# Both last weight units of four row products multiplied together, left columns first, and a new order of the instruction streams

## The chip, the cores and the metric

The kernel runs on eight NeuronCores of one Trainium2 chip. Each core computes 128 rows of the result from inputs that it reads itself; nothing passes between cores. The metric is the device time of the slowest core in microseconds, as the median over runs.

## The reference

One encoder layer on two sequences of 512 tokens (width 1024), then a final norm. Cut to what matters:

```
u = rms_norm(x);  q, k, v, z, xbc, dt, gate = split(u @ w_in)
y_attn = windowed_gqa(q, k, v, sink) @ w_br_attn          # units "wa" below
y_ssm  = rms_norm(ssd(conv(xbc), dt) * silu(z)) @ w_br_ssm # units "wb"
x += (sig(g0) * y_attn + sig(g1) * y_ssm) @ w_out          # units "wo"
qc = rms_norm(x) @ w_q_cross                               # units "wq"
x += softmax(qc k_mem^T) v_mem @ w_o_cross                 # units "wc"
x += (silu(h @ w_gate) * (h @ w_up)) @ w_down              # units "gu", "down"
y  = rms_norm(x)
```

Four times a [128 x 1024] activation is multiplied by a [1024 x 1024] weight: w_br_attn, w_out, w_q_cross and w_o_cross.

## The kernel before, in words

All weights are cut into units of 1 MB ([128 x 2048] float32), listed by `unit_order` in the order of their use. SyncE loads a unit into one of 5 raw slots (later up to 14), and each load waits until the slot's last unit has been used (semaphore `w_used`, one count per unit, in order). To keep float32 precision, every unit is split: `Weights.high` on ScalarE (L342) rounds it to fp32r into one of three `w_hi` buffers, `Weights.low` on VectorE (L348) writes the difference over the raw copy. `high` of unit u waits until unit u-3 has been used, as there are three buffers (`NR_HI`). `product` (L366, L369, L370) then issues three matmuls: high by high, high by low, low by high.

`rows_of` multiplies one unit of a row product: two 128-row pieces of the weight, each by the left 512 and the right 512 columns, that is four products or 12 matmuls of 512 columns. The left columns gather in one PSUM bank, the right ones in the next. Four units make a row product. Only in the fourth are the left columns done first, after which `half_done` is signalled, and then the right ones; the other three go piece by piece. `attention_branch`, `out_product`, `cross_query` and `cross_out` are the four callers. `cross_out` reads `o_hi`, `o_lo`, and its result is added to `resid` (`add_cross`, L2272), scaled (`scale_resid`, L2280) and turned by TensorE transposes (L614) for the feed-forward part. `w.wait` before a unit waits for that unit's `low`.

The streams of the five engines and the queue of SyncE's transfers are each written out by hand, as flat lists of calls at the end of `tensor_program`, `scalar_program`, `vector_program`, `gpsimd_program` and `sync_program`. Every engine takes its list strictly in order; a waiting call holds all those behind it.

The state-space part works in four groups g. `project` (six tiles per group), `read_tile` (ScalarE copies from PSUM), `pad` (GpSimd, L1853), `convolve` (VectorE, four L2065 instructions), `silu` (ScalarE, L1302), `conv_turn` (TensorE, L724). In each group the running sums are needed by all partitions: `store_sums` writes them to DRAM once, `load_sums(g)` reads two rows of 512 KB back, `shift(g)` (GpSimd, L1862) and `log_decay(g)` (VectorE, L2083) use them, `decayed` (L2093), `diagonal` (L700), `finish_y` (L2118) and `gate_y` (L2125, L2129) follow, and `turn_y` (L614).

Of the kernel before, what the change touches and what calls it, by code (L numbers as in the profile page):

```python
# [381 lines left out]
def sync_program(sp, m, sem, landed, x_landed, dram):  # L382
# [90 lines left out]
    tokens(0)  # L473
    load_identity()
    tokens(1)
    first_half()
    tokens(2)
    load_token_gain()
    tokens(3)
    unit("x", 0, 0)  # L480
    load_constants()
    load_rows()
    load_step_weights()
    load_taps()
    unit("x", 0, 1)
    unit("q", 0, 1)
    unit("q", 0, 0)
    unit("q", 1, 1)
    unit("q", 1, 0)
    unit("bc", 0)  # L490
    unit("z", 0, 0)
    load_reach()
    unit("x", 1, 0)
    unit("z", 0, 1)
    unit("x", 1, 1)
    unit("bc", 1)
    store_sums()
    load_sums(0)
    unit("z", 1, 0)
    unit("x", 2, 0)  # L500
    unit("z", 1, 1)
    load_sums(1)
    unit("wb", 0, 0)
    unit("wb", 0, 1)
    load_branch_gain()
# [3 lines left out]
    unit("x", 3, 0)  # L509
    unit("z", 2, 1)  # L510
    unit("wb", 1, 0)
    load_sums(2)
    unit("wb", 1, 1)
    unit("x", 3, 1)
    unit("bc", 3)
    unit("z", 3, 0)
    unit("z", 3, 1)
    unit("k")
    unit("wb", 2, 0)
    unit("wb", 2, 1)  # L520
    load_sums(3)
    unit("v")
    unit("gate", 0, 0)
    unit("gate", 0, 1)
    unit("gate", 1, 1)
    unit("gate", 1, 0)
    unit("gate", 2, 0)
    unit("gate", 2, 1)
    unit("gate", 3, 0)
    unit("gate", 3, 1)  # L530
    load_memory_gain()
# [5 lines left out]
    unit("mk", 1)  # L537
    unit("wa", 0)
    unit("wa", 1)
    unit("mk", 3)  # L540
    load_gain("g_cross", 0)
    unit("wa", 3)
    unit("wa", 2)
    unit("mv", 0)
    unit("wo", 1)
    unit("wo", 0)
    load_resid()
    unit("wo", 2)
    unit("wo", 3)
    unit("wq", 0)  # L550
    unit("mv", 1)
    unit("wq", 1)
    unit("wq", 2)
    unit("wq", 3)
    unit("mv", 3)
    unit("wc", 0)
    unit("mv", 2)
    unit("wc", 2)
    unit("wc", 1)
    unit("gu", 0, 0)  # L560
    load_gain("g_ffn", 2)
    unit("gu", 0, 1)
    unit("wc", 3)
# [3 lines left out]
    unit("gu", 1, 0)  # L567
    unit("gu", 2, 1)
    unit("gu", 2, 0)
    unit("down", 2)  # L570
    unit("down", 0)
    unit("gu", 4, 1)
    unit("gu", 3, 0)
    unit("gu", 5, 1)
    unit("gu", 4, 0)
    unit("gu", 6, 1)
    unit("gu", 5, 0)
    unit("gu", 6, 0)
    unit("down", 3)
    unit("down", 6)  # L580
    unit("gu", 7, 1)
    unit("down", 4)
    unit("gu", 7, 0)
    unit("down", 5)
    unit("down", 7)
    unit("gu", 8, 0)
    unit("gu", 8, 1)
    unit("gu", 9, 0)
    unit("gu", 9, 1)
    unit("gu", 10, 0)  # L590
    unit("gu", 10, 1)
# [9 lines left out]
def tensor_program(pe, m, sem, w):  # L601
# [55 lines left out]
    def rows_of(u, kt, hi, lo, bank, first, last):  # L657
# [9 lines left out]
        mm.then_inc(sem["w_used"], 1)  # L667

# [221 lines left out]
    def attention_branch(i):  # L890
        if i % 2 == 0:
            pe.wait_ge(sem["turn_lo"], TURN["o", i // 2] + 1)
        if i == 0:
            pe.wait_ge(sem["proj_read"], len(RESULTS))
            pe.wait_ge(sem["o_read"], 2)
        rows_of(U["wa", i], 2 * i, m.o_hi, m.o_lo, 0, i == 0, i == 3)
# [5 lines left out]
    def out_product(i):  # L902
        if i % 2 == 0:
            pe.wait_ge(sem["turn_lo"], TURN["merged", i // 2] + 1)
        if i == 0:
            pe.wait_ge(sem["mixed"], 2)
        rows_of(U["wo", i], 2 * i, m.t_hi, m.t_lo, 2, i == 0, i == 3)
# [120 lines left out]
    project(1, 4)
    project(1, 5)
    own_columns("z", 1, 0)  # L1030
    conv_turn(1, 1)
    own_columns("z", 1, 1)
    conv_turn(1, 2)
    diagonal(0)
    conv_turn(1, 3)
    project(2, 0)
    conv_turn(1, 4)
    turn_y(0)
    project(2, 1)
    states(1, 0)  # L1040
    branch(0, 0)
    states(1, 1)
    branch(0, 1)
    states(1, 2)
    correlate(1)
    offsets(1, 0)
    offsets(1, 1)
    project(2, 2)
    conv_turn(2, 0)
    project(2, 3)  # L1050
    project(2, 4)
    conv_turn(2, 1)
    project(2, 5)
# [4 lines left out]
    own_columns("z", 2, 1)  # L1058
    turn_y(1)
    conv_turn(2, 4)  # L1060
    project(3, 0)
    project(3, 1)
    states(2, 0)
    branch(1, 0)
    branch(1, 1)
    states(2, 1)
# [7 lines left out]
    project(3, 4)  # L1074
    conv_turn(3, 1)
    project(3, 5)
# [11 lines left out]
    correlate(3)  # L1088
    states(3, 1)
    branch(2, 1)  # L1090
# [5 lines left out]
    offsets(3, 0)  # L1096
    offsets(3, 1)
    own_columns("gate", 1, 0)
    diagonal(3)
    own_columns("gate", 1, 1)  # L1100
# [17 lines left out]
    memory_keys(1, 0)  # L1118
    scores(1, 0)
    memory_keys(1, 1)  # L1120
    turn_probs(0, 0)
    turn_probs(0, 1)
    scores(1, 2)
    turn_probs(0, 2)
    scores(1, 4)
    memory_keys(2, 0)
    turn_probs(0, 3)
    memory_keys(2, 1)
    turn_probs(0, 4)
    scores(1, 6)  # L1130
    turn_probs(0, 5)
    attend(0, 0)
    attend(0, 1)
    turn_probs(1, 0)
# [7 lines left out]
    attend(1, 0)  # L1142
    attend(1, 1)
    turn_attended(0)
# [3 lines left out]
    attention_branch(2)  # L1148
    attention_branch(3)
# [5 lines left out]
    out_product(2)  # L1155
    out_product(3)
# [19 lines left out]
    cross_out(2)  # L1176
    cross_out(3)
# [1653 lines left out]
```

## Time and profile before

| | |
|---|---|
| three runs | 545.29, 546.16 and 557.62 us, median 546.16 us |
| the profiled execution | 540.93 us by its own time, span 539.1 us on the slowest core |
| TensorE busy | 503.3 us, 93% |
| VectorE, ScalarE, GpSimd busy | 426.9, 349.0 and 92.2 us |
| moved | 117.47 MB, 218 GB/s on the mean |
| granted TensorE clock, mean by core | 0.981 to 0.992 |

A number behind an instruction in the timeline is its start and its duration; the bracket gives the idle time of that engine ahead of it and what ended it.

### The profile page before, as it was taken

What the parts mean: (1) busy time and instruction counts of PE and PEld (TensorE: products, weight loads), DVE (VectorE), ACT (ScalarE), POOL (GpSimd) and SP (SyncE); (2) the same over time, 40 slices, a digit from 0 to 9 for tenths busy, and PEclk for the clock granted to TensorE, in tenths of its full rate; (3) what the DMA queues carried; (4) which work ended last, traced back from release to release, by engine and by line L of the source; (5) the groups of instructions that cost most, each with busy time, mean ns of one, the idle gap of its engine ahead of it and who ended that gap; (6) DMA issues with size and microseconds to landing.
All of it is one profiled execution on the core that took longest, in us unless ns stands there. A gap on an engine that the chain in (4) does not pass through costs nothing.

```text
span 539.1 us, 6908 instructions; the slowest of 8 cores (536.3 to 539.1 us)
## 1 busy us (share of the span) xinstructions
PE 503.3 (93%) x2673; PEld 420.6 (78%) x2673; DVE 426.9 (79%) x459; ACT 349.0 (65%) x415; POOL 92.2 (17%) x122
## 2 busy tenths in 40 slices
PE   2899999978999799999999899999999989999995
PEld 2888786667778677888977689978889868888784
DVE  1787886899979968999987977367865588988995
ACT  3885684466845538456677767645667688777773
POOL 0112031743453431535100000000000000000000
PEclk9999999989999889999999999999999999999999
DMA  8952934549242746275699961188989899799961
GB/s 202 319 179 102 297 117 117 198 138 308 100 157 78 131 181 235 78 172 219 224 291 324 332 240 74 56 259 268 319 268 278 264 346 334 260 290 342 340 237 40
DMA packets 18672, 117.47 MB, mean 218 GB/s; under 512 B 2192, under 2 KB 2640, under 8 KB 5968
## 3 DMA queue, kind: packets, MB, share of 16 engines
q1 hardware_dynamic: 18640, 117.03, 67.1%
q8 instruction: 21, 0.34, 0.3%
q14 instruction: 11, 0.09, 0.1%
HBM read 116.47 MB, written 0.56 MB: 217 GB/s over the span
## 4 chain that ended last, share of the span: by engine, by line
PE 69%; DVE 12%; DMA 10%; ACT 4%; issue 3%; POOL 1%; SPq 0%; DVEq 0%; ACTq 0%
PE ps L366 20%; PE ps L370 19%; PE ps L369 19%; DVE work L2065 4%; DMA late<-w_all_dram 3%; DVE ring L348 2%; DMA work<-x_all_dram 2%; PE ps L854 2%; DMA late<-mem_dram 2%; DMA work<-sums_dram 2%; ACT w_hi L342 1%; PE ps L680 1%; DMA ring<-w_all_dram 1%; PE ps L839 1%; PE ps L694 1%
## 5 line engine op out<-in xcount | busy, mean ns | idle before, releaser
L348 DVE TENSOR_TENSOR ring<-ring,w_hi 128x2048 fp32r<-128x2048 f32 x69 | 158.2, 2299 | 21.9 <-ACT w_hi L342 21.5
L342 ACT ACTIVATE w_hi<-ring 128x2048 fp32r<-128x2048 f32 x69 | 132.2, 1920 | 42.4 <-PE ps L370 33.0
L366 PE MATMUL ps<-tokens,w_hi 128*128 128x512 f32 (+2 forms) x288 | 104.8, 364 | 5.9 <-DVE ring L348 3.4
L369 PE MATMUL ps<-tokens,w_hi 128*128 128x512 f32 (+2 forms) x288 | 100.3, 348 | 0.0
L370 PE MATMUL ps<-tokens,ring 128*128 128x512 f32 (+2 forms) x272 | 96.0, 353 | 0.0
L1230 ACT ACTIVATE work<-ps 128x512 f32<-128x512 f32 (+3 forms) x88 | 47.3, 553 | 66.9 <-PE ps L370 25.2
L2065 DVE SCALAR_TENSOR_TENSOR work<-work,taps,work 128x512 f32<-128x512 f32 (+1 forms) x96 | 79.0, 824 | 5.5 <-POOL work L1853 2.8
L366 PEld LDWEIGHTS ps<-tokens,w_hi 128*128 128x128 f32 x288 | 56.3, 195 | 15.3 <-issue 8.9
L366 PE MATMUL ps<-w_hi,work 128*128 128x512 f32 x164 | 65.7, 400 | 1.8 <-DVE work L1963 1.8
L370 PE MATMUL ps<-w_hi,work 128*128 128x512 f32 x164 | 64.5, 393 | 0.0
L369 PEld LDWEIGHTS ps<-tokens,w_hi 128*128 128x128 f32 x288 | 56.3, 196 | 7.5 <-issue 1.2
L1853 POOL TENSOR_TENSOR work<-work,con 128x6 f32<-128x6 f32 (+1 forms) x88 | 41.2, 497 | 109.3 <-ACT work L1230 109.3
L370 PEld LDWEIGHTS ps<-tokens,ring 128*128 128x128 f32 x272 | 53.1, 195 | 6.7
L366 PE MATMUL ps<-w_hi,tokens 128*128 128x256 f32 (+1 forms) x168 | 57.9, 344 | 0.0
L370 PE MATMUL ps<-w_hi,tokens 128*128 128x256 f32 (+1 forms) x168 | 56.3, 335 | 0.0
L369 PE MATMUL ps<-ring,tokens 128*128 128x512 f32 (+1 forms) x136 | 47.0, 346 | 0.0
L366 PEld LDWEIGHTS ps<-w_hi,work 128*128 128x128 f32 x164 | 30.8, 188 | 9.1 <-DVE work L1963 2.3
L370 PEld LDWEIGHTS ps<-w_hi,work 128*128 128x128 f32 x164 | 30.8, 188 | 7.0
L348 DVE TENSOR_TENSOR late<-late,w_hi 128x2048 fp32r<-128x2048 f32 x14 | 32.0, 2288 | 4.6 <-ACT w_hi L342 4.6
L370 PEld LDWEIGHTS ps<-w_hi,tokens 128*128 128x128 f32 x168 | 31.6, 188 | 3.6
L366 PEld LDWEIGHTS ps<-w_hi,tokens 128*128 128x128 f32 x168 | 31.7, 189 | 3.4 <-issue 0.5
L342 ACT ACTIVATE w_hi<-late 128x2048 fp32r<-128x2048 f32 x14 | 27.0, 1926 | 9.3 <-PE ps L370 7.5
(208 smaller groups left out, 842.3 us busy)
## 6 DMA issues: line engine op xcount, KB each, us to landing
ring<-w_all_dram SPq DMA_DIRECT2D x69, 1024.0 KB, 8.1
late<-w_all_dram SPq DMA_DIRECT2D x14, 1024.0 KB, 11.4
tokens<-w_all_dram SPq DMA_DIRECT2D x11, 1024.0 KB, 14.4
work<-sums_dram SPq DMA_DIRECT2D x8, 512.0 KB, 7.9
work<-w_all_dram SPq DMA_DIRECT2D x4, 1024.0 KB, 15.0
work<-x_all_dram SPq DMA_DIRECT2D x4, 512.0 KB, 8.8
ring<-w_all_dram SPq DMA_DIRECT2D x2, 512.0 KB, 9.9
late<-g_ssm_dram SPq DMA_DIRECT2D x1, 1024.0 KB, 9.4
```

The source lines that it names most:

```text
L342: act.activation(m.w_hi[:, u % NR_HI], m.raw[SLOT[u]], ACT.Copy).then_inc(sem["w_hi_ready"], 1)
L348: dve.tensor_tensor(m.w_lo[SLOT[u]], m.raw[SLOT[u]], m.w_hi[:, u % NR_HI].bitcast(F32), ALU.subtract).then_inc(sem["w_lo_dve"], 1)
L366: mm = pe.matmul(out, l_hi, r_hi, start=start, stop=False)
L369: pe.matmul(out, l_hi, r_lo, start=False, stop=False)
L370: return pe.matmul(out, l_lo, r_hi, start=False, stop=stop)
L680: mm = pe.matmul(ps[:, 6 if a else 5], m.b_tm[:, OTHERS[a]], m.xs[:, OTHERS[a]], start=a < 2, stop=a != 1)
L694: pe.matmul(ps[:, 7 - a], m.conv_c, m.states[:, a], start=True, stop=True).then_inc(sem["off_done"], 1)
L839: mm = pe.transpose(ps[:, 6 + n % 2, i * P:(i + 1) * P], m.s_att[:, it, h, kb * P:(kb + 1) * P], ident)
L854: mm = pe.matmul(ps[:, 1, i * HD:(i + 1) * HD], m.pt[:, (3 * i + kb) // 4, c * P:(c + 1) * P], m.v_att[:, kb, g * HD:(g + 1) * HD], start= ...
L1230: act.activation(out, src, func, scale=scale).then_inc(sem[signal], 1)
L1853: pool.tensor_tensor(dst, src, mask, ALU.mult).then_inc(sem["padded"], 1)
L2065: dve.scalar_tensor_tensor(dst, src, m.taps[:, c:c + 1], dst, ALU.mult, ALU.add).then_inc(sem["conv_step"], 1)
```

## The change

1. A new helper, `rows_end`, takes the last two units of each of the four row products together, in three parts: the left columns of both units (12 matmuls, then `half_done`), the right columns of the third unit (6 matmuls, then `w_used`), the right columns of the fourth (6 matmuls, then `w_used`). It waits for the low part of the fourth unit before the first part.
2. `read_cross_query(0)` on ScalarE waits for `half_done` in place of the last unit.
3. All five instruction lists have another order.

```
+    def rows_end(u, hi, lo, bank, part):
+        if part == 0:
+            w.wait(pe, u + 1)
+        n = 1 if part else 0
+        for j in ((0, 1), (0,), (1,))[part]:
+            for i in range(2):
+                kt = 4 + 2 * j + i
+                mm = product(pe, ps[:, bank + n], (hi[:, kt], lo[:, kt]),
+                             w.parts(u + j, i * D + n * BANK, i * D + (n + 1) * BANK), False, j == 1 and i == 1)
+        mm.then_inc(sem["w_used" if part else "half_done"], 1)
...
+    def cross_out_end(part):
+        if part == 0:
+            pe.wait_ge(sem["co_lo"], 2)
+        rows_end(U["wc", 2], m.o_hi, m.o_lo, 0, part)
...
     def read_cross_query(n):
         if n == 0:
+            act.wait_ge(sem["half_done"], 4)
+            act.wait_ge(sem["q_scale"], 1)
+        else:
             act.wait_ge(sem["w_used"], U["wq", 3] + 1)
-            act.wait_ge(sem["q_scale"], 1)
```

Of the new orders, those that the prediction speaks of, before and after:

```
SyncE before:  store_sums, load_sums(0), z 1 0, x 2 0, z 1 1
SyncE after:   load_branch_gain, store_sums, z 1 1, z 1 0, load_sums(0), x 2 0
VectorE before: store_rows, rest_query(0), rest_query(1), x 1 1, bc 1, convolve(0, 5), log_decay(0),
                mask(0), convolve(1, 0), read_offset(0, 0), read_offset(0, 1), convolve(1, 1)
VectorE after:  x 1 1, bc 1, running_sums, store_rows, convolve(0, 5), rest_query(0), rest_query(1),
                convolve(1, 0), convolve(1, 1), mask(0), log_decay(0), z 1 0, read_offset(0, 0)
VectorE before: convolve(2, 4), join_offsets(1), finish_y(1), gate_y(1), x 3 0
VectorE after:  convolve(2, 4), x 3 0, join_offsets(1), finish_y(1), gate_y(1)
TensorE before: z 2 1, turn_y(1), conv_turn(2, 4), project(3, 0), project(3, 1)
TensorE after:  z 2 1, project(3, 0), turn_y(1), project(3, 1), conv_turn(2, 4)
TensorE before: project(0, 5), running_sums, conv_turn(0, 2), z 0 0
TensorE after:  project(0, 5), z 0 0, running_sums, conv_turn(0, 2), z 0 1
TensorE before: attend(1, 0), attend(1, 1), turn_attended(0), turn_attended(1)
TensorE after:  attend(1, 0), turn_attended(0), attend(1, 1), turn_attended(1)
TensorE before: cross_query(3), memory_values(2), turn_cross_query(0), turn_cross_query(1)
TensorE after:  cross_query_end(2), turn_cross_query(0), memory_values(2), turn_cross_query(1)
VectorE before: gu 0 0, add_cross(0), add_cross(1), scale_resid(2, 0), scale_resid(2, 1)
VectorE after:  gu 0 0, add_cross(0), scale_resid(2, 0), add_cross(1), scale_resid(2, 1)
```

## Rows read from the trace of the kernel before

**Rows 1.** The page, busy time of each engine with its share and instructions

```profile
PE 503.3 (93%) x2673; PEld 420.6 (78%) x2673; DVE 426.9 (79%) x459; ACT 349.0 (65%) x415; POOL 92.2 (17%) x122
```

**Rows 2.** Waits of TensorE: line, releaser, us in total, times, longest

```profile
PE ps L785 <- DVE work L1974: 9.6, 2, 7.8
PE ps L724 <- ACT work L1302: 4.1, 1, 4.1
PE ps L366 <- DVE ring L348: 3.4, 3, 1.7
...
PE ps L614 <- DVE work L2280: 1.6, 2, 1.4
...
PE ps L931 <- ACT work L1230: 0.2, 1, 0.2
```

**Rows 3.** Windows: length, busy by engine (instructions), granted clock, transfer share, GB/s

```profile
106.00:110.60 4.60, 0.50 (x3) 0.07 (x1) 4.42 (x8) 4.52 (x5) 0.67 (x4) 0.93 0.00 0
110.60:114.00 3.40, 3.39 (x12) 2.88 (x12) 3.30 (x3) 3.32 (x4) 2.65 (x4) 0.59 0.00 0
126.40:132.00 5.60, 3.86 (x30) 3.42 (x29) 5.53 (x5) 3.15 (x4) 1.97 (x2) 1.00 0.88 316
...
181.90:186.00 4.10, 1.34 (x10) 0.87 (x9) 4.07 (x4) 1.58 (x4) 1.22 (x1) 0.89 0.93 116
186.00:192.00 6.00, 5.98 (x14) 4.78 (x15) 4.21 (x8) 2.01 (x4) 3.50 (x1) 0.51 0.99 290
...
372.80:384.20 11.40, 11.29 (x48) 8.93 (x48) 10.66 (x8) 7.91 (x5) 0.00 (x0) 1.00 1.03 327
...
440.00:531.00 91.00, 90.80 (x405) 73.37 (x404) 79.49 (x55) 68.95 (x56) 0.00 (x0) 1.00 0.84 285
```

**Rows 4.** Timeline of ScalarE and VectorE inside the row products wa and wc

```profile
357.16 1.92 ACT L342 ACTIVATE w_hi<-ring 128x2048 fp32r<-128x2048 f32 x1 [2.95 <-PE ps L370]
...
426.55 1.92 ACT L342 ACTIVATE w_hi<-ring 128x2048 fp32r<-128x2048 f32 x1 [1.73 <-PE ps L370]
...
359.11 2.29 DVE L348 TENSOR_TENSOR ring<-ring,w_hi 128x2048 fp32r<-128x2048 f32 x1 [2.37 <-ACT w_hi L342]
...
428.50 2.29 DVE L348 TENSOR_TENSOR ring<-ring,w_hi 128x2048 fp32r<-128x2048 f32 x1 [0.26 <-ACT w_hi L342]
```

**Rows 5.** Timeline of TensorE: starts of products wa, wc, and what follows wc

```profile
353.99 0.50 PE L366 MATMUL ps<-w_hi,o_hi 128*128 128x512 f32 x1 [0.42 <-DVE o_lo L1963]
...
423.43 0.47 PE L366 MATMUL ps<-w_hi,o_hi 128*128 128x512 f32 x1
...
436.19 1.26 PE L614 MATMUL ps<-con,work 128*128 128x128 f32 x8 [1.38 <-DVE work L2280]
438.25 0.50 PE L366 MATMUL ps<-w_hi,work 128*128 128x512 f32 x1 [0.81 <-DVE work L1963]
```

**Rows 6.** Timeline of SyncE, GpSimd, VectorE and TensorE, 84 to 132 us

```profile
84.48 0.81 SPq L425 DMA_DIRECT2D work<-sums_dram  x2
...
94.09 1.90 POOL L1862 TENSOR_TENSOR work<-work,sums 128x1024 f32<-128x1024 f32 x1 [10.89 <-DMA work<-sums_dram]
...
96.02 2.98 DVE L2083 SCALAR_TENSOR_TENSOR work<-work,sums 128x128 f32<-128x128 f32 x8 [6.39 <-POOL work L1862]
...
99.32 6.13 DVE L2065 SCALAR_TENSOR_TENSOR work<-work,taps,work 128x512 f32<-128x512 f32 x4
...
107.47 3.11 DVE L2065 SCALAR_TENSOR_TENSOR work<-work,taps,work 128x512 f32<-128x512 f32 x4
...
131.27 0.47 PE L366 MATMUL ps<-tokens,w_hi 128*128 128x512 f32 x1 [1.74 <-DVE ring L348]
```

**Rows 7.** Timeline of VectorE and TensorE, 176 to 187 us

```profile
179.62 0.68 DVE L2112 TENSOR_TENSOR y<-y,work 128x512 f32<-128x512 f32 x1
...
183.73 0.66 PE L614 MATMUL ps<-con,work 128*128 128x128 f32 x4 [1.58 <-DVE work L2129]
...
186.02 0.77 PE L366 MATMUL ps<-tokens,w_hi 128*128 128x512 f32 x1 [1.20 <-DVE ring L348]
```

More of the change, by code:

```diff
@@ L1058, in tensor_program @@
     own_columns("z", 2, 1)
+    project(3, 0)
     turn_y(1)
+    project(3, 1)
     conv_turn(2, 4)
-    project(3, 0)
-    project(3, 1)
+    branch(1, 0)
     states(2, 0)
-    branch(1, 0)
+    states(2, 1)
     branch(1, 1)
-    states(2, 1)
     states(2, 2)
@@ L1088, in tensor_program @@
     correlate(3)
+    branch(2, 1)
+    offsets(3, 0)
     states(3, 1)
-    branch(2, 1)
     values(0)
@@ L1576, in scalar_program @@
+    sum_decays()
+    silu(0, 4)
+    read_turned(0, 3)
+    read_tile(1, 0)
     keep_own(0)
+    read_tile(1, 1)
+    silu(0, 5)
+    silu(1, 0)
     read_turned(0, 4)
-    read_tile(1, 0)
+    read_tile(1, 2)
     read_states(0, 0)
-    silu(0, 5)
+    read_turned(1, 0)
     read_states(0, 1)
-    read_tile(1, 1)
+    silu(1, 1)
+    unit("z", 1, 0)
+    unit("z", 1, 1)
     decay(0)
-    read_tile(1, 2)
-    unit("z", 1, 0)
-    silu(1, 0)
+    read_turned(1, 1)
     read_tile(1, 3)
-    unit("z", 1, 1)
@@ L1679, in scalar_program @@
     unit("gate", 1, 0)
+    unit("gate", 1, 1)
     read_states(3, 1)
-    unit("gate", 1, 1)
+    keep_own(3)
     unit("gate", 2, 0)
+    read_gate(0)
     unit("gate", 2, 1)
-    read_gate(0)
     read_gate(1)
@@ L1724, in scalar_program @@
     read_probs(1, 3)
+    unit("wa", 2)
     read_probs(1, 4)
@@ L1803, in scalar_program @@
     unit("down", 4)
+    hidden(4)
     unit("gu", 7, 0)
+    unit("gu", 7, 1)
     hidden(5)
-    silu_hidden(6)
-    unit("gu", 7, 1)
     unit("down", 5)
     unit("gu", 8, 0)
-    silu_hidden(7)
+    silu_hidden(6)
     unit("gu", 8, 1)
@@ L1920, in gpsimd_program @@
     weigh_others(1, 2)
+    shift(1)
+    pad(2, 0)
     pad(2, 1)
+    skip(1)
     weigh_own(1)
@@ L2426, in vector_program @@
     unit("wb", 0, 0)
-    log_decay(1)
-    convolve(1, 5)
     rest_y(0)
     unit("wb", 0, 1)
+    convolve(1, 5)
+    log_decay(1)
+    unit("x", 2, 1)
+    unit("bc", 2)
     convolve(2, 0)
-    unit("x", 2, 1)
     mask(1)
-    unit("bc", 2)
+    unit("z", 2, 0)
     read_offset(1, 0)
@@ L2447, in vector_program @@
     gate_y(1)
-    unit("x", 3, 0)
-    rest_y(1)
     unit("wb", 1, 0)
-    log_decay(2)
     convolve(2, 5)
     unit("wb", 1, 1)
+    rest_y(1)
+    log_decay(2)
+    unit("x", 3, 1)
     convolve(3, 0)
-    unit("x", 3, 1)
     convolve(3, 1)
@@ L2481, in vector_program @@
     unit("gate", 0, 0)
+    unit("gate", 0, 1)
+    read_offset(3, 0)
     both_ways(3)
-    unit("gate", 0, 1)
     decayed(3)
@@ L2578, in vector_program @@
     cross_normed(3)
+    unit("wc", 1)
     rest_cross(0)
[L2580 removed]
     rest_cross(1)
@@ L2598, in vector_program @@
     unit("gu", 2, 1)
+    unit("down", 0)
+    product_hidden(1)
     low_hidden(0)
-    product_hidden(1)
-    unit("down", 0)
     unit("gu", 3, 0)
@@ L2604, in vector_program @@
     unit("down", 1)
+    product_hidden(2)
     low_hidden(1)
-    product_hidden(2)
     unit("gu", 4, 0)
     unit("gu", 4, 1)
+    unit("down", 2)
     product_hidden(3)
-    unit("down", 2)
     low_hidden(2)
```

476 lines of the change are left out of this document (239 added, 237 removed).

## The prediction, as recorded before the result was known

> **What bounds the kernel now.** I read the page first: TensorE is busy 503.3 us of 539.1, no other engine over 79% [rows 1]. So the end is set by the sum of TensorE's work and of the places where it stands still, and a change of order can only win back stand-stills and slow clock, or add them. Next the waits of TensorE [rows 2]. The largest, 9.6 us, is the start, ahead of the first weight matmul; 4.1 us is one wait for a silu, 3.4 us are three waits for the low part of a unit. Then I laid windows on these places [rows 3]. In the 4.6 us from 106.0 TensorE works 0.5 us; in the 3.4 us behind that the granted clock is 0.59. From 181.9 to 186.0 it works 1.34 us of 4.1, and in the 6.0 us behind that the clock is 0.51, which is its lower level, 1.2 GHz: work that takes 3.0 us at the full 2.4 GHz takes 6. In the row products and in the feed-forward part (90.8 us busy of 91) there is nothing to win [rows 3].
>
> VectorE is the engine behind the mid-kernel stand-stills. It stands for 6.39 us before 96.02, because the next item of its list, `log_decay(0)`, wants the sums that come back through DRAM [rows 6]; then it has so much queued that TensorE waits twice for it, until 131.27 [rows 6].
>
> **The four row products: the new wait.** A product of four units is 48 matmuls in 11.4 us [rows 3], so 2.8 us for a unit of 12. In wa the first unit starts at 353.99 and ends near 356.8; only then may ScalarE write the high part of the fourth unit (three buffers), which it starts at 357.16, and VectorE follows at 359.11 for 2.29 us, so the fourth unit is ready at 361.4 [rows 4, 5]. In the old code TensorE wants it three units after the start, at 362.4. It is in time by 1.0 us. The new code wants it after two units, at 353.99 + 5.6 = 359.6, and stands 1.8 us. In wc the same: start 423.43, two units to 429.0, ready at 428.50 + 2.29 = 430.8, again 1.8 us [rows 4, 5]. The chain (a unit's end, 1.92, 2.29, and some 0.3 between them) is 4.6 us against the 2.8 us of one unit, in all four products, and no order can hide it while nothing else of TensorE's stands inside a product. Cost 4 x 1.8 = 7.2 us. Ends: 6.0 us if VectorE and ScalarE hand over faster, 9 us if another entry of VectorE's list (2.29 us) gets ahead once.
>
> The third unit is now released after 18 matmuls in place of 12, so 1.4 us later. The high parts and the loads behind it have the fourth unit's 1.4 us and a whole `memory_values` or the next stage as cover: I put nothing, with an end of 1 us if that cover fails.
>
> **What the earlier left half gives.** Half a result is now done 2.8 us ahead of the product's end, before 1.4 us. Behind wc TensorE stood 1.38 us and 0.81 us for scaling and turning [rows 5]. Now the left half is added and scaled (0.7 us each) before the product ends, so the first transpose starts at once, and the chain behind it ends some 0.8 us earlier; VectorE still has the right half to do, 1.4 us in two instructions. Behind wo the first scaled half is now there before the product ends: 0.2 us, which is what its wait for L2280 took (1.6 us in two waits, less the 1.4 behind wc) [rows 2]. Behind wq the query's left half turns ahead of `memory_values(2)`, and the 0.2 us wait of L931 has nothing left to wait for [rows 2]. Before wa the transpose of the first attended half only moves between the two `attend` calls: what it did under VectorE's reading of the second half it now does earlier, and TensorE waits there instead, 0. With 0.8 us behind wc that makes 1.2 us; ends 0 and 2.6 us (all of these waits).
>
> **First stretch, 84 to 131 us.** `convolve(1, 0)` and `convolve(1, 1)` move ahead of `log_decay(0)`, so into VectorE's hole of 6.39 us. They cost 6.13 + 3.11 = 9.2 us where they were, the first slowed by something beside it [rows 6]. Against this the sums come later. The rows leave about 1.7 us later, since `running_sums` on TensorE stands behind another 2.8 us of work. In SyncE's list two units of 1 MB stand between the store and the two loads. From issue at 84.48 to the shift at 94.09 the loads took 9.6 us with nothing just ahead [rows 6]. The two units could cost nothing, or their whole 2 MB at the 327 GB/s of a busy window [rows 3], 6.2 us; I take half, 3.3 us. So `log_decay(0)` starts near 101 in place of 96.0: 5.0 us late with 9.2 us of work already done, and VectorE arrives 4.2 us earlier at the unit that TensorE awaited to 131.27. TensorE has that to win: it lost 4.1 + 1.7 us of waiting and 1.4 us of slow clock there, 7.2 us [rows 2, 3]. Gain 4.2 us; ends 0 (9.2 less 1.7 and 6.2, and GpSimd's share) and 7.2 us.
>
> The convolutions are the place for a rule. The same four instructions took 3.11 us in one row and 6.13 us in another, which began when GpSimd's long multiplications ran [rows 6]. The Trainium skill (SBUF — State Buffer, section SBUF: two separate sides) says that VectorE's instructions with two SBUF inputs and GpSimd's take a shared pair of ports whole, and the other engine waits; the doubled row agrees with it. By that rule the moved convolutions meet GpSimd's weighing of the other chunks instead of its own-chunk masks, and keep part of the 3 us: the gain of this stretch would be 1.2 us in place of 4.2 us, and the time 546.0 us, inside the forecast's own range.
>
> **Second stretch, 176 to 192 us.** TensorE waited 1.58 us for `gate_y(1)` before `turn_y(1)` and 1.20 us for the low part of x 3 0, and then ran 6.0 us at half clock [rows 3, 7]: 2.8 + 3.0 = 5.8 us. In the new order x 3 0 comes before join, finish and gate, so its 2.3 us begin at 179.6 in place of some 183.6, and it is ready at 181.9, just when TensorE ends z 2 1; `turn_y(1)` moves behind the 5.7 us of `project(3, 0)`, far enough for the gate [rows 7]. Late next would be the weights of the branch, for which TensorE now has two projections of cover. Gain 5.0 us; ends 0 and 5.8 us.
>
> **The rest.** In the start, the transfer that the first chain awaits is still the fifth issued and has the same bytes ahead: 0. In the feed-forward part the lists swap silu, product and low calls by one or two places, with VectorE 79.5 us busy of 91 as the cover [rows 3]: 0, and up to 3 us if a hidden tile comes late a few times. The groups 2 and 3 and the attention show almost no waits and keep their cover: 0, ends -1 and +2.
>
> **The sum** against the profiled execution: 540.9 + 7.2 - 1.2 - 4.2 - 5.0 = 537.7 us. The runs shown have a median of 546.2 us, 5.2 us above that one execution, so I forecast 546.2 - 3.2 = 543.0 us, a little faster, and well inside the 2% (10.9 us) that a measurement of this kernel can tell from no change.
>
> **Rivals.**
> 1. The front gives little: the sums come 6 us later and meet a waiting VectorE, and only half of the second stretch is won, since the convolutions meet GpSimd. For it: 9.6 us for 1 MB of sums is already slow [rows 6]. By the Trainium skill (DMA: Bandwidth & Descriptors, Queues, rings and completion order) each transfer engine takes the descriptors of SyncE's ring in their order, so both units would be fetched first, as this rival has it; no row shows it either way. Against it: the work moved into the hole is longer than the delay. Time: 546.2 + 7.2 - 1.2 - 2.5 = 549.7 us. Chance 0.22.
> 2. Slower: the new waits inside the row products pull the clock down. Place: behind each `w.wait` of the fourth unit. Price: as after 186.0, 3.0 us each [rows 3], so 12 us in all and 555.0 us. It decides once 1.8 us of waiting inside dense work suffices. For it: 1.58 and 1.20 us did so together. Against it: the single 1.74 us before 131.27 left the clock at 1.00 in its window [rows 3, 6]. Chance 0.08.
> 3. The early left half and the orders work in full: both stretches won whole (13.0 us), joints 2.6 us, and the four waits shortened to 6 us. Time: 546.2 + 6 - 2.6 - 13.0 = 536.6 us. Chance 0.15.
> 4. The change does not bring another schedule where it counts: TensorE's stand-stills only move to the next late item, stretch by stretch, and the four waits are paid from slack that opens elsewhere. Time 546 us. Chance 0.10.
>
> **The numbers.** The forecast has 0.45, with 539.5 to 546.5 us of its own. The range goes from 535.5 to 551.5 us: it takes in rivals 1, 3 and 4 and leaves out rival 2 and the far ends. Faster by over 2% (below 535.2) needs more than rival 3: 0.09. Slower by over 2% (above 557) needs rival 2 with the front lost: 0.04. Within 2%: 0.87.
>
> **What would show it.** In the trace after, each of the four products should have one TensorE wait of 1.5 to 2.2 us for L348 two units after its start, and behind wc only one wait of about 1 us before the transposes. `log_decay(0)` should begin near 101 with two convolutions done, the wait of 4.1 us for L1302 be gone or halved, and the clock stay at 1.00 from 182 to 192. The prediction is wrong if the four waits are absent, if a clock below 1 follows them, or if new waits of more than 2 us appear between 130 and 350 us or in the feed-forward part.

## The result and the profile after

The changed kernel took 550.62 us in the median of six runs (548.67 to 562.54), the kernel before 545.58 us beside it. The ratio is 1.0096, with an interval of 1.0074 to 1.0117: 5.2 us slower. The forecast was 543.0 us, 3.2 us faster. The time lies inside the range, but on the other side of no change. Ratios in this document compare executions in which neither half of the chip is in the slower state that some executions of any kernel fall into, and "mean core" is the mean span of the cores in those halves whose four granted clocks were all 0.97 or more.

TensorE executes the same 2673 matmuls and is busy for 505.7 us in place of 503.3 [rows 1]. The page after, busy time by engine and the granted clock in tenths by slice:

```profile
PE 505.7 (92%) x2673; PEld 422.6 (77%) x2673; DVE 429.7 (79%) x459; ACT 348.3 (64%) x415; POOL 92.1 (17%) x122
...
PEclk9899999988999999999999799999999999999998
```

Of the 7.8 us between the two slowest cores (546.9 and 539.1 us) 2.4 are busy time, for which the slice at a clock of 0.7 near 300 us can account, and the rest are stand-stills. The waits of TensorE on the slowest core, 2 (line, releaser, us in total, times, longest), which answer to [rows 2]:

```profile
PE ps L366 <- DVE ring L348: 9.9, 6, 1.7
PE ps L797 <- DVE work L2012: 8.1, 1, 8.1
PE ps L736 <- ACT work L1338: 4.2, 4, 2.1
PE ps L366 <- DVE tokens L2017: 3.4, 2, 3.2
PE ps L614 <- DVE tokens L2001: 2.2, 1, 2.2
PE ps L614 <- DVE late L2256: 1.6, 1, 1.6
PE ps L614 <- DVE work L2318: 1.1, 1, 1.1
...
PE ps L1013 <- DVE work L2362: 1.0, 1, 1.0
```

The wait for low parts went from 3.4 us in three to 9.9 us in six. Four of the six are the predicted ones; the other two are 1.7 us at 131 us and 1.3 us at 236. The four stand on all eight cores, at 1.69 to 1.73 us each. The timeline of TensorE on core 2 (start, duration, in brackets the idle time ahead):

```profile
362.37 0.47 PE L366 MATMUL ps<-w_hi,o_hi 128*128 128x512 f32 x1 [1.71 <-DVE ring L348]
...
383.24 0.47 PE L366 MATMUL ps<-w_hi,work 128*128 128x512 f32 x1 [1.73 <-DVE ring L348]
...
402.90 0.47 PE L366 MATMUL ps<-w_hi,work 128*128 128x512 f32 x1 [1.71 <-DVE ring L348]
...
436.71 0.47 PE L366 MATMUL ps<-w_hi,o_hi 128*128 128x512 f32 x1 [1.70 <-DVE ring L348]
...
444.01 0.66 PE L614 MATMUL ps<-con,work 128*128 128x128 f32 x4 [1.07 <-DVE work L2318]
```

Windows on the same core (length, busy by engine, granted clock, transfer share, GB/s), the first to set beside [rows 3], the next two behind two of the new waits, the last the feed-forward part:

```profile
182.00:192.00 10.00, 10.00 (x47) 8.14 (x46) 9.47 (x10) 5.26 (x8) 5.85 (x8) 1.00 0.57 210
...
360.00:372.00 12.00, 10.29 (x61) 8.79 (x60) 9.56 (x8) 5.64 (x3) 0.00 (x0) 1.00 0.87 328
380.00:392.00 12.00, 10.27 (x58) 8.56 (x57) 8.94 (x8) 6.76 (x6) 0.00 (x0) 1.00 0.77 245
...
440.00:531.00 91.00, 88.74 (x394) 71.20 (x393) 78.54 (x57) 69.94 (x57) 0.00 (x0) 1.00 0.89 306
```

The second stretch is dense at full clock, as predicted, and the four waits do not pull the clock down: it is 1.00 around them. The first stretch is where the reading must begin. SyncE, GpSimd and VectorE on core 2, which answer to [rows 6]:

```profile
83.71 0.51 SPq L416 DMA_DIRECT2D sums_dram<-work  x1
84.27 1.06 SPq L409 DMA_DIRECT2D ring<-w_all_dram  x2
85.55 2.05 SPq L425 DMA_DIRECT2D work<-sums_dram  x2
...
86.73 3.81 DVE L2103 SCALAR_TENSOR_TENSOR work<-work,taps,work 128x512 f32<-128x512 f32 x4 [0.43 <-POOL work L1891]
91.16 4.47 DVE L2103 SCALAR_TENSOR_TENSOR work<-work,taps,work 128x512 f32<-128x512 f32 x4 [0.62 <-POOL work L1891]
98.55 0.49 DVE L2112 TENSOR_TENSOR work<-ps,con 128x128 f32<-128x128 f32 x2 [2.92 <-PE ps L699]
...
101.20 1.90 POOL L1900 TENSOR_TENSOR work<-work,sums 128x1024 f32<-128x1024 f32 x1 [7.69 <-DMA work<-sums_dram]
...
104.02 3.91 POOL L1920 TENSOR_TENSOR work<-work,dt 128x1024 f32<-128x1024 f32 x2
...
103.13 5.47 DVE L2121 SCALAR_TENSOR_TENSOR work<-work,sums 128x128 f32<-128x128 f32 x8 [4.09 <-POOL work L1900]
```

From the issue of the sums to the shift it is 15.65 us, before 9.6 us [rows 6]; by core it is 12.7 to 16.2 us, before 7.3 to 9.6. `log_decay(0)` starts at 103.1 and takes 5.47 us in place of 2.98, beside GpSimd's L1920. The two moved convolutions are done by 95.6, but VectorE then stands again, 2.92 us for a product that `mask(0)` reads (L2112) and 4.09 us for the shift.

To compare stretches I took from each profile the start of the same instruction on every core, and the median over the eight. B0, B1, B2 are the starts of the branch products of groups 0 to 2, "last matmul" is the start of the last one:

| us | first product to B0 | B0 to B1 | B1 to B2 | B2 to the start of wa | wa to wc | wc to the last matmul |
|---|---|---|---|---|---|---|
| before | 127.1 | 55.2 | 48.6 | 108.1 | 69.4 | 108.8 |
| after | 128.7 | 50.6 | 50.2 | 106.1 | 74.3 | 110.2 |

The row products cost 4.9 us between wa and wc, which holds three of the four waits. B0 comes 1.6 us later in place of 4.2 us earlier. The step to B1 wins 4.6 us and the step to B2 gives 1.6 us of it back; on each core 0.9 us of this is the wait for a low part near 237, now 1.3 us and before 0.4. (Medians of single steps don't add up exactly.)

The cores differ more than before: from 537.1 to 546.9 us, in the profile before from 536.3 to 539.1. Windows of 290 to 310 us on cores 0 and 2:

```profile
290.00:310.00 20.00, 18.03 (x122) 15.67 (x121) 16.84 (x24) 14.33 (x21) 0.00 (x0) 1.00 1.00 324
290.00:310.00 20.00, 16.21 (x73) 13.77 (x72) 12.77 (x19) 12.46 (x15) 0.00 (x0) 0.74 1.01 332
```

| core, after | 0 | 1 | 2 | 3 | 4 | 5 | 6 | 7 |
|---|---|---|---|---|---|---|---|---|
| span, us | 537.1 | 545.1 | 546.9 | 539.9 | 546.7 | 537.1 | 539.6 | 546.3 |
| start of B0 | 140.7 | 145.6 | 144.4 | 141.6 | 145.9 | 141.8 | 143.2 | 148.5 |
| granted clock, 290 to 310 | 1.00 | 0.83 | 0.74 | 0.83 | 0.83 | 1.00 | 1.00 | 0.91 |
| wait for L2362 | - | 0.4 | 1.0 | - | 1.2 | - | - | 0.6 |

The four slow cores are those that reach B0 last, lose 1.8 to 5.2 us to the clock near 300 (20 us times what is missing from 1.00), and wait for L2362; core 3 has the clock and not the rest. Ahead of that clock TensorE waits in the transposes for the memory: on core 0 once, 1.80 us, on core 2 for 1.62 and 2.16 us within 3.3 us. The kernel before has this clock too, 0.83 to 0.91 on six cores, but not on core 1, whose trace the rows show. So the prediction could not see this place.

### The profile page after: what moved, and what is told of

It is laid out like the page before. It is cut to its first block, busy times and chain, and to the rows that moved or that the text cites. A ratio compares the mean times of both kernels' runs of the same rounds, so it can differ in the third digit from the quotient of the medians.

```text
span 546.9 us, 6909 instructions; the slowest of 8 cores (537.1 to 546.9 us)
## 1 busy us (share of the span) xinstructions
PE 505.7 (92%) x2673; PEld 422.6 (77%) x2673; DVE 429.7 (79%) x459; ACT 348.3 (64%) x415; POOL 92.1 (17%) x122
## 4 chain that ended last, share of the span: by engine, by line
PE 66%; DVE 13%; DMA 11%; ACT 5%; issue 2%; SPq 1%; POOL 1%; ACTq 0%; DVEq 0%
PE ps L366 19%; PE ps L370 18%; PE ps L369 18%; DMA ring<-w_all_dram 6%; DVE ring L348 6%; ACT w_hi L342 3%; DVE work L2103 3%; DMA work<-sums_dram 3%; DMA work<-x_all_dram 2%; PE ps L866 2%; PE ps L692 1%; PE ps L614 1%; DVE work L2121 1%; PE ps L851 1%; PE ps L712 1%
## 5 line engine op out<-in xcount | busy, mean ns | idle before, releaser
L2103 DVE SCALAR_TENSOR_TENSOR work<-work,taps,work 128x512 f32<-128x512 f32 (+1 forms) x96 | 74.3, 778 | 5.0 <-POOL work L1891 2.3
L1266 ACT ACTIVATE work<-ps 128x512 f32<-128x512 f32 (+2 forms) x88 | 47.4, 551 | 44.8 <-PE ps L370 25.8
L366 PE MATMUL ps<-w_hi,tokens 128*128 128x256 f32 (+1 forms) x168 | 59.1, 352 | 0.4 <-ACT work L1266 0.4
L370 PE MATMUL ps<-w_hi,tokens 128*128 128x256 f32 (+1 forms) x168 | 56.7, 338 | 0.0
## 6 DMA issues: line engine op xcount, KB each, us to landing
late<-g_ssm_dram SPq DMA_DIRECT2D x1, 1024.0 KB, 11.7
```

Of the source, the lines that this page charges most:

```text
L366: mm = pe.matmul(out, l_hi, r_hi, start=start, stop=False)
L370: return pe.matmul(out, l_lo, r_hi, start=False, stop=stop)
L1266: act.activation(out, src, func, scale=scale).then_inc(sem[signal], 1)
L2103: dve.scalar_tensor_tensor(dst, src, m.taps[:, c:c + 1], dst, ALU.mult, ALU.add).then_inc(sem["conv_step"], 1)
```

## The experiments

Ratios are to the kernel before on the same chip. For `e5` to `e8` there is no such ratio; there I compare the mean core, beside the same mean of the kernel before, 539.1 us. The theory of the prediction is that new waits, earlier halves and the two stretches are separate terms; its main rival was that the front gives little.

### Ends and order apart

`e1_ends_only`: `rows_end` and its callers in the kernel before, all lists otherwise as before.

```diff
-    attention_branch(2)
-    attention_branch(3)
+    attention_end(0)
+    attention_end(1)
+    attention_end(2)
... (out, cross_query and cross_out the same)
```

> The order of the kernel before, with only the four row products ended the new way. Theory: the fourth unit's low part is ready 4.6 us after the first unit's end and is wanted 2.8 us after it, so TensorE waits 1.7 us for L348 in each of the four products, 6.8 us in all, less about 1.2 us behind them: ratio to before 1.010 (1.008 to 1.013). Rival, that the new order carries the loss and the ends alone are harmless: ratio 1.000, waits under 0.5 us.

Measured: ratio 1.0087 (1.0063 to 1.0110), 4.7 us; by the mean core 6.0 us (547.5 and 541.5). The four waits are there. TensorE on core 2 around the last of them and behind wc:

```profile
434.49 0.47 PE L366 MATMUL ps<-w_hi,o_hi 128*128 128x512 f32 x1 [1.70 <-DVE ring L348]
441.66 1.26 PE L614 MATMUL ps<-con,work 128*128 128x128 f32 x8 [1.38 <-DVE work L2318]
443.73 0.50 PE L366 MATMUL ps<-w_hi,work 128*128 128x512 f32 x1 [0.81 <-DVE work L2001]
```

Behind wc the 1.38 and 0.81 us of [rows 5] stay as they were: with `add_cross(1)` still ahead of `scale_resid(2, 0)` on VectorE, the earlier left half brings nothing.

`e2_order_only`: the changed kernel's lists with the old `rows_of(..., i == 3)` and callers.

> The new order in all five lists, with the four row products ended the old way. Theory (the ends cost 6 us and the head of the new order gives back about nothing on the slower cores): ratio to before 0.998 to 1.001, no TensorE wait of 1.7 us inside the four products, stretch 84 to 145 us as in the changed kernel. Rival, that the order carries the loss: 1.008 or more.

Measured: 0.9943 (0.9922 to 0.9964), 3.1 us faster, and 3.7 us by the mean core (537.8 beside 541.5): better than the theory, and the opposite of the rival. Steps: 129.3 to B0, 50.6, 50.2, wa to wc 70.6. Behind wc TensorE on core 2 waits 0.24 and 0.67 us. So the order shortens that joint without the new ends.

### The place of the wait

`e3_late_wait`: the changed kernel, in `rows_end`:

```diff
         if part == 0:
-            w.wait(pe, u + 1)
+            w.wait(pe, u)
...
         for j in ((0, 1), (0,), (1,))[part]:
+            if part == 0 and j == 1:
+                w.wait(pe, u + 1)
```

> The changed kernel, but the wait for the fourth unit's low part stands between the third unit's left columns and the fourth unit's, 6 matmuls (1.4 us) later. Theory: each of the four waits falls from 1.7 to 0.3 us, 5.6 us in all: ratio to before 0.998 to 1.001. Rival, that the release of the third unit 1.4 us later is what hurts the stages behind: the waits fall and the time stays within 2 us of the changed kernel, ratio 1.006 or more.

Measured: 0.9962 (0.9938 to 0.9986), somewhat better than the theory. In wa TensorE waits 0.21 us in place of 1.71, and wa to wc takes 70.2 us. From 1.0096 to 0.9962 it is 1.3%, 7.3 us, for four waits that add up to 6.85 us and of which 0.2 us each are left; the two intervals leave 2 us either way. Closer is the step: wa to wc falls by 4.1 us, and the three waits in it by 4.5. So the waits cost about their length, and the price is not in the two-unit grouping but in where `w.wait` stands.

### The sums

`e4_sums_first`: the changed kernel, SyncE's list:

```diff
     store_sums()
+    load_sums(0)
     unit("z", 1, 1)
     unit("z", 1, 0)
-    load_sums(0)
```

> The changed kernel with load_sums(0) back in front of the two units z 1 1 and z 1 0 in SyncE's list. Theory: the sums land 8 us after their issue instead of 13 to 16, log_decay(0) starts near 95 to 97 instead of 99 to 106, and the first branch product starts 3 to 5 us earlier; some of it is lost later: ratio to before 1.001 to 1.006. Rival, that VectorE's own work with GpSimd's contention bounds this stretch: the first branch product starts less than 1 us earlier, ratio unchanged at 1.009.

Measured: 1.0014 (0.9999 to 1.0028), 4.5 us under the changed kernel. The three steps of the chain on core 2:

```profile
85.19 0.81 SPq L425 DMA_DIRECT2D work<-sums_dram  x2
...
93.14 2.34 POOL L1900 TENSOR_TENSOR work<-work,sums 128x1024 f32<-128x1024 f32 x1
...
98.62 5.47 DVE L2121 SCALAR_TENSOR_TENSOR work<-work,sums 128x128 f32<-128x128 f32 x8
```

The shift is 8 us behind the issue on this core, 8.0 to 10.2 by core, not 12.7 to 16.2. B0 comes 3.4 us earlier. But `log_decay(0)` keeps its 5.47 us: this part is not the transfer's.

`e10_sums_behind`: the kernel before, SyncE's list:

```diff
     store_sums()
-    load_sums(0)
     unit("z", 1, 0)
     unit("x", 2, 0)
+    load_sums(0)
```

> The kernel before with one edit: load_sums(0) behind the units z 1 0 and x 2 0 in SyncE's list. Theory A (the ring is taken in order, so the sums pay both units in full): shift(0) starts 15 to 16 us after the store and not 9.6, log_decay(0) some 6 us later than now, and the branch of group 0 starts 5 to 6 us later, since VectorE has nothing put into its hole here; ratio 1.008 to 1.012. Rival B (transfers of several issues share the engines, so half is hidden): the shift 12 to 13 us behind the store, the branch 2 to 3 us later, ratio 1.003 to 1.006. Rival C (the branch is set by something else): within 1 us, ratio 0.999 to 1.002.

Measured: 1.0192 (1.0161 to 1.0223), 10.4 us; B0 8.5 us later. More than any theory said, and core 0 shows why:

```profile
82.94 8.86 SPq L409 DMA_DIRECT2D ring<-w_all_dram  x2
91.84 0.91 SPq L425 DMA_DIRECT2D work<-sums_dram  x2
...
103.52 1.90 POOL L1862 TENSOR_TENSOR work<-work,sums 128x1024 f32<-128x1024 f32 x1 [20.58 <-DMA work<-sums_dram]
...
120.03 1.11 PE L724 MATMUL ps<-con,work 128*128 128x128 f32 x4 [13.80 <-ACT work L1302]
```

The two units took SyncE 8.86 us to issue, as the second had to wait for its slot, and the sums stood behind it in the list. The shift is 11.7 us behind their issue and 20.6 us behind the store's end. TensorE then waits 13.8 us for one silu, and from 108 to 125 its granted clock is 0.60 on this core. Here nothing fills VectorE's hole, and the delay shows almost whole; the changed kernel has 9.2 us of convolutions in it and shows 1.6 us. That the convolutions make this difference is a reading: the two kernels differ in more than that.

### The convolutions in the hole

`e15_hole_only`: the kernel before, with two lists changed:

```diff
 VectorE:
+    convolve(1, 0)
+    convolve(1, 1)
     log_decay(0)
     mask(0)
-    convolve(1, 0)
...
-    convolve(1, 1)
 GpSimd:
+    pad(1, 0)
+    pad(1, 1)
     shift(0)
-    pad(1, 0)
     skip(0)
-    pad(1, 1)
```

> The kernel before with the first stretch's edit alone: VectorE's convolve(1, 0) and convolve(1, 1) ahead of log_decay(0), and GpSimd's pad(1, 0) and pad(1, 1) ahead of shift(0); the sums stay where they are. This is the gain that the prediction put at 9.2 us of work less what is lost beside GpSimd. Theory G (VectorE's lead is real but half of it is eaten by GpSimd, as log_decay(0) then takes 5.5 us in place of 3.0, and TensorE has only its waits to give): the waits of 107 to 131 us fall from 4 to 6 us to 3 us or less, the branch of group 0 starts 1 to 3 us earlier, ratio 0.995 to 0.999. Rival (the stand-stills are set by silu and read-outs on ScalarE, whose list stays as it is): branch within 0.7 us, ratio 0.999 to 1.002.

Measured: 0.9961 (0.9928 to 0.9994), 2.1 us, in theory G's range; B0 at 140.1 in place of 141.9. The wait of [rows 6] before 131.27 is gone on every core, but one of 3.4 us stays at 107 to 110. The next step gives a part of it back: B0 to B1 takes 56.8 us in place of 55.2. GpSimd, VectorE, ScalarE and TensorE on core 3:

```profile
95.39 1.90 POOL L1862 TENSOR_TENSOR work<-work,sums 128x1024 f32<-128x1024 f32 x1
...
100.78 2.19 DVE L2083 SCALAR_TENSOR_TENSOR work<-work,sums 128x128 f32<-128x128 f32 x8
```

```profile
103.00 1.06 ACT L1230 ACTIVATE work<-work 128x1024 f32<-128x1024 f32 x1 [6.42 <-DVE work L2083]
...
106.94 1.28 ACT L1302 ACT_TABLE_LOAD   x1
108.23 0.72 ACT L1302 ACTIVATE work<-work,taps 128x512 f32<-128x512 f32 x1
```

```profile
109.01 1.12 PE L724 MATMUL ps<-con,work 128*128 128x128 f32 x4 [3.44 <-ACT work L1302]
```

`convolve(1, 0)` and `convolve(1, 1)` were done by 101, yet the silu of the first stands in ScalarE's list behind `decay(0)` (the first row), which wants `log_decay(0)`, a high part, and a table load. The 4.1 us wait that I counted among VectorE's was this list's. In the new order `silu(1, 0)` is ahead of `decay(0)`. Two things went otherwise than expected. `log_decay(0)` took 2.19 us and not 5.5: GpSimd does nothing beside it here. And the shift came 11.84 us behind the issue on every core, where the kernel before has 7.3 to 9.6, since `pad(1, 1)` ahead of it waited for ScalarE.

### The second stretch, piece by piece

`e7_second_stretch`: the kernel before, the two moves that the prediction named:

```diff
 VectorE:
+    unit("x", 3, 0)
     join_offsets(1)
     finish_y(1)
     gate_y(1)
-    unit("x", 3, 0)
 TensorE:
-    turn_y(1)
     conv_turn(2, 4)
     project(3, 0)
+    turn_y(1)
     project(3, 1)
```

> The kernel before, with two calls moved: x 3 0 in front of join_offsets(1) on VectorE, turn_y(1) behind project(3, 0) on TensorE. Theory: the waits of 1.6 and 1.2 us near 183 us and the half clock behind them go, the time between the first branch products of groups 0 and 1 falls from 55.2 to about 51 us; what arrives at the end is 2 to 5 us, ratio 0.991 to 0.996. Rival, that later stages take it back (the transfers of the memory, the clock behind turn_memory): 0.998 to 1.000.

Measured: mean core 538.6 us beside 539.1; B0 to B1 54.7 us. Both predicted waits are gone, and one of 2.27 us is new, on every core. TensorE on core 4, that wait and the window behind it, and ScalarE:

```profile
189.15 0.50 PE L366 MATMUL ps<-tokens,w_hi 128*128 128x512 f32 x1 [2.27 <-ACT zs L1230]
...
190.00:194.00 4.00, 4.00 (x12) 3.13 (x11) 3.89 (x14) 2.52 (x3) 1.39 (x4) 0.57 0.66 279
```

```profile
186.91 0.60 ACT L1230 ACTIVATE late<-ps 128x512 fp32r<-128x512 f32 x1 [7.45 <-PE ps L614]
...
188.50 0.60 ACT L1230 ACTIVATE zs<-ps 128x512 f32<-128x512 f32 x1
```

ScalarE stood 7.45 us before the turned y, which now comes later, and `read_z(2)`, whose PSUM `project(3, 1)` needs, is behind it. The half clock has not gone either: it follows this single wait on six of the eight cores (0.57 in the window above; 1.00 from 189 to 194 on core 2).

`e9_scalar_too`: e7 and, on ScalarE, `read_z(2)` ahead of `high_y(1)`.

> The kernel before, with three edits in the second stretch: VectorE's low part of x 3 0 ahead of join_offsets(1), TensorE's turn_y(1) behind project(3, 0), and ScalarE's read_z(2) ahead of high_y(1). The second alone had moved the stand-still: TensorE waited 2.27 us for the read of z, since ScalarE stood 7.4 us before high_y(1). Theory S (ScalarE's order is the third piece): the 2.3 us wait is gone, clock 1.00 from 182 to 192, the step from the branch of group 0 to that of group 1 falls from 55.2 to about 51 us, the sum of this step and the next from 103.8 to about 100, and the time is 3 to 4.5 us under the kernel before, ratio 0.992 to 0.995. Rival (the time goes to the next late item, whatever the order): another wait of 1 to 3 us in 180 to 200, step 54 or more, ratio 0.998 to 1.001.

Measured: 1.0002 (0.9976 to 1.0028), in the rival's range. B0 to B1 is 50.6 us, as in the changed kernel, but B1 to B2 is 52.0. TensorE and VectorE on core 0:

```profile
204.95 0.57 PE L366 MATMUL ps<-tokens,w_hi 128*128 128x512 f32 x1 [1.99 <-DVE ring L348]
```

```profile
198.05 4.55 DVE L2065 SCALAR_TENSOR_TENSOR work<-work,taps,work 128x512 f32<-128x512 f32 x4
202.53 2.28 DVE L348 TENSOR_TENSOR ring<-ring,w_hi 128x2048 fp32r<-128x2048 f32 x1
```

`e13_unit_too`: e9 and, on VectorE, the low part of x 3 1 (the last row) ahead of `convolve(3, 0)` (the one above).

> The kernel of e9_scalar_too with a fourth edit: VectorE's low part of x 3 1 ahead of convolve(3, 0). With three edits the stand-still had moved behind the branch: TensorE waited 2.0 us at 202 to 205 for the low part of x 3 1 and the step from the branch of group 1 to that of group 2 rose from 48.6 to 52.0 us. Theory S (each late item of the new order has to be put in front before the gain stays): that wait is gone, the two steps together take 99.5 to 101 us in place of 103.8 before and 102.6 with three edits, ratio 0.992 to 0.996. Rival (the gain goes on to the next late item): a new wait of 1 to 2 us in 205 to 245, the two steps together 102 or more, ratio 0.998 to 1.001.

Measured: 0.9969 (0.9932 to 1.0006), between the two ranges. The 2.0 us wait at 202 to 205 is gone; in its place core 7 shows two, with their cause on VectorE:

```profile
230.75 0.50 PE L366 MATMUL ps<-w_hi,tokens 128*128 128x512 f32 x1 [0.63 <-DVE ring L348]
236.84 0.42 PE L366 MATMUL ps<-tokens,w_hi 128*128 128x384 f32 x1 [2.05 <-DVE ring L348]
```

```profile
233.56 6.18 DVE L348 TENSOR_TENSOR ring<-ring,w_hi 128x2048 fp32r<-128x2048 f32 x2
```

On the median of cores 2 to 7 (cores 0 and 1 ran at a clock of 0.94) B0 to B1 takes 50.6 us and B1 to B2 51.7, together 102.3. In the trace the rival's marks are there. One stand-still was chased over three engines and 50 us: 2.8 us in two waits at 182, 2.3 at 189, 2.0 at 205, 2.05 at 237. In time the three kernels give 0.5, 0.9 and 2.1 us by the mean core (538.6, 538.1, 537.0 beside 539.0 to 539.1). Both ratios, of `e9` and of `e13`, have no change in their interval, so it is not shown that a part stays with each move.

### Together, and the parts that were left

`e5_order_sums`: e2 with the sums first, as in e4. `e6_late_sums` (run again as `e11_late_sums_again`): e3 with the sums first. `e8_old_tail`: e5 with all lists as before from the memory's transposes on.

> The new order with the row products ended the old way, and load_sums(0) in front of z 1 1 and z 1 0. Theory (the two losses are separate and add): the ratio of the order alone, 0.994, less the 0.8% that the sums gave with the new ends, 0.986 to 0.989. Rival, that both repairs win the same time back: 0.992 to 0.994.

> The changed kernel with both repairs but the new ends kept: the wait for the fourth unit stands behind the third unit's left columns, and load_sums(0) is in front. Theory: 0.988 to 0.991, about 1 us above the same kernel with the old ends. Rival, that the earlier left half has a worth of its own beyond 1 us: below 0.986.

> The head of the new order with load_sums(0) in front, and from the memory's transposes on the kernel before in all five lists, its ends included. Theory: the feed-forward part of the new order is 1.3 us longer by the median core, and the attention costs nothing: ratio 0.984 to 0.987. Rival, that the tail's order is worth nothing either way: equal to the kernel with the whole new order, within 0.1%.

Measured: mean core 533.9, 534.3 and 534.5 us beside 539.1. The three agree within 0.6 us: behind the memory's transposes neither the new order nor the new ends with their late wait are worth a measurable time. Beside 539.1 these are 0.990, 0.991 and 0.991. So `e5` lies between its theory and its rival, `e6` at the end of its theory, and `e8` is close to its rival, not to its theory.

> The changed kernel with the wait for the fourth unit placed behind the third unit's left columns and the sums loaded ahead of the two units, as one run before, whose comparison had no undisturbed run of the kernel before to stand against. The two effects add (0.9962 and 1.0014 against 1.0096 for the change): 1.0096 - 0.0134 - 0.0082 = 0.988; expected 0.987 to 0.991. If the two gains lean on the same slack: 0.993 or more.

Measured: 0.9934 (0.9916 to 0.9953), 541.4 us. 0.988 was expected, and beside e3's 0.9962 the earlier sums give 1.5 us in place of 4.5, as the rival has it. But these are differences of ratios, each good to some 2 us, and at its own place the gain is the same: B0 starts 3.1 us earlier than in e3, and 3.4 us earlier in e4 than in the changed kernel.

`e12_silu_back`: e11, on ScalarE:

```diff
+    silu(0, 1)
     unit("z", 0, 0)
     unit("z", 0, 1)
-    silu(0, 1)
```

> The kernel of e11 with silu(0, 1) put back ahead of the high parts of z 0 0 and z 0 1 in ScalarE's list. In the changed kernel TensorE waits for it between 63 and 67 us, 0.6 to 3.6 us by core. Theory: this wait is a cost of its own, so it vanishes and the branch of group 0 starts 0.5 to 1.5 us earlier than in e11; ratio to e11 0.997 to 0.999. Rival: the weights come in at their own pace there, TensorE only waits for z 0 0 a little later, and the branch starts within 0.3 us of e11.

Measured: 0.9910 (0.9887 to 0.9933). TensorE's waits at 63 to 67 us are gone but for 0.4 us on one core, and B0 stays where it was (140.9 in place of 140.5). The intervals of the two overlap: whether that wait was worth anything is not settled.

`e14_old_ends_silu`: e12 with the old ends.

> The new order with the sums loaded ahead of the two units and silu(0, 1) put back (e12_silu_back), but with the row products of the kernel before in place of the new ends. Theory (the new ends are worth nothing even where their wait is placed late, as the earlier left half only saves 0.3 us behind wc and costs 0.4 us more behind wo and wq): the same as e12 within its interval, ratio 0.989 to 0.992, wa to wc 69.0 us in place of 70.0. Rival (they are worth the 1.2 us of the prediction): 0.993 to 0.995.

Measured: 0.9902 (0.9873 to 0.9930), 538.5 us in the median, the fastest of all. Wa to wc is 69.0 us, beside 70.0 with the new ends. The theory holds: without their wait the new ends are worth nothing, and by the step rather cost 1 us, of which 0.7 are the 0.2 us left of three waits. What remains of the new order is what helps: the lists up to the memory's transposes, with the sums where they were. They win 1.6 us up to B0 and 3.0 us from B0 to B2.

## Why the prediction was right and wrong

**The four waits: right.** 1.8 us each was forecast, 1.70 to 1.73 us measured, at the place named, on every core, and the three between wa and wc cost 4.9 us. That the chain from a unit's end to the next low part is longer than one unit's work could be read from three durations.

**Their clock: right.** Rival 2 wanted the clock to fall behind them; it stayed at 1.00 behind all four on all eight cores.

**The earlier left half, -1.2 us: wrong.** e14 against e12 puts the whole of the new ends, late wait and all, at +0.4 us by the ratios, +1.0 by the step from wa to wc and +1.6 by the mean core (534.2 and 532.6), none of them a gain. The 2.2 us behind wc did fall to 1.1, but the old ends with the new order of VectorE's list have 0.9 (e2), and the new ends with the old list 2.2 (e1). I gave to the product what belongs to the order of `scale_resid(2, 0)` and `add_cross(1)`. Behind wo the wait stayed at 1.0 us.

**The first stretch, -4.2 us: the step that turned the sign.** B0 came 1.6 us later. Four things in it were off.
- The sums: I took half of the two units' 6.2 us. They arrive 15.65 us behind their issue in place of 9.6: 6.0 us, all of it; by the median of the cores it is 5.7 us (13.9 and 8.2). I had that in rival 1, at 0.22. By the Trainium skill (DMA: Bandwidth & Descriptors, Queues, rings and completion order) each transfer engine consumes the descriptors of a ring in order; the trace agrees with it, and that rule would have given the upper bound as the value.
- The store of the rows: I had it 1.7 us later. By the median of the cores it is issued 3.1 us later (84.1 and 81.0 us). TensorE also has a new wait of 0.6 to 3.6 us for `silu(0, 1)` at 63 to 67 us, which I had at nothing; e12 takes it away and B0 stays where it was.
- `log_decay(0)`: it took 5.47 us in place of 2.98, as GpSimd's L1920 runs beside it; with GpSimd idle it took 2.19 (e15). It ends at 108.6 in place of 99.0 [rows 6], 9.6 us later, and 12.0 us later by the median of the cores (108.0 and 96.0), against 9.2 us of work already done: the forecast lead of 4.2 us is nothing, and by the median a delay. By the Trainium skill (SBUF — State Buffer, SBUF: two separate sides) VectorE with two SBUF inputs and GpSimd lock each other out of a port pair; the rows agree. I applied this to the convolutions, which took 3.81 and 4.47 us in their new place and so 1 us less than before, and not to the instruction that they displaced.
- The waits to be won: with the sums' loads in place, moving the convolutions gives 2.1 us (e15) and not the 7.2 that I counted, because the first wait is ScalarE's list; that the shift came late there may hide a part. In the changed kernel that wait is gone, as I had it, but others for silus stand in its place: on core 2 0.6 us at 65, 2.1 at 117 and 1.4 at 129.

**The second stretch, -5.0 us: right in place, wrong in cause and in what follows.** The step fell by 4.6 us, with the clock at 1.00. I read its 5.8 us from core 1, where the clock fell behind the two waits; they stand on all eight cores, and it fell on five. But the two moves that I named give 0.5 us (e7). `read_z(2)` is the piece that I did not see, and the next step gave 1.6 us back. I named what would be late next (the branch's weights); it was a PSUM read-out on ScalarE, and then low parts.

**The rest, 0: off by about 1 us.** Wc to the end rose by 1.4 us. The fourth wait less the shorter joint is 1.7 - 1.1 = 0.6 us of that. The rest is not settled: the new wait for L2362, 1.0 us on core 2, is there on four cores only, and e14, which has it on four cores too, takes no longer from wc to the end than the kernel before.

**The sum.** For the order I had -9.2 us, e2 has -3.1. For the ends I had +6.0, e1 has +4.7 by the ratio and +6.0 by the mean of cores. The order's miss of 6 us alone turns the sign. Rival 1, 549.7 us at a chance of 0.22, was the better account: the sums 6 us late, and about half of the second stretch kept (3.0 us of 5.8 from B0 to B2), though not for the reason that it gave.

**Open.** By the ratios the parts add up to +1.6 us (+4.7 - 3.1) and the whole is +5.2. A part of the difference is the metric, the slowest of eight cores. It lies 4.7 us above the mean of the eight in the changed kernel's runs (548.0 and 543.3) and 3.2 to 4.0 in those of the kernel before, so 0.7 to 1.5 us come from cores that drift apart, at the places of the table by core. By the mean core the parts give +2.3 us (+6.0 - 3.7), and the median core of the two profiles +3.6 (542.5 and 538.9). What then remains, 1 to 2 us, is within what the intervals leave to chance; no run tests it.

## What to carry to other kernels

A wait inside a dense product cost its full length here, and grouping two units doesn't need it at the group's head: put it ahead of the first instruction that reads the late half. When work is moved into an engine's hole, first ask what made the hole; a small load that others wait for belongs ahead of bulk loads in its queue, since it pays their bytes and even their waits for a slot. Before a stand-still is counted as won, follow its releaser through the list of the engine that releases it: here a late silu was late by its place behind another item, not by its input.

## What the runs showed of the hardware

- Two loads of 512 KB waited for what was ahead in their queue: 7.3 to 9.6 us by core with nothing just ahead, 12.7 to 16.2 us behind 2 MB.
- The same eight instructions of `log_decay(0)` took 2.19 us with GpSimd idle (e15), 2.98 us in the kernel before, beside GpSimd's L1853 and L1871, and 5.47 us in the kernels in which GpSimd's L1920 ran beside them.
- Waits of 1.7 us in dense TensorE work, four of them some 20 to 34 us apart, left the granted clock at 1.00 on all eight cores. A single wait of 2.27 us (e7) was followed by a stretch at half clock on six of eight cores, one of 2.0 us (e9) on four of eight. The 1.58 and 1.20 us within 3 us of each other had brought it to 0.51 on core 1 [rows 3, 7]; it fell there on five of eight cores. The same wait thus costs its length on one core, and up to 3 us more on another.
